# Six places for split weight units, the output bias computed once, and aligned mixer buffers in a hybrid decoder block

## The diff under test

There are six places for split units, and units are split four ahead. Four places stay where they were; the other two lie, for the upper halves, in the memory of `x_sb` (the mixers' result) and, for the lower halves, in that of `rows_sb` (the normed rows), so that their first use waits until these have been stored. The output bias leaves the turns: before turn 0 the gates of all experts are transposed and stacked three times (high, high, low part) and multiplied with the bias rows of all experts, stacked as high, low, high; the result, 512 x 1024, is added to `out` by four DMAs that accumulate. Buffers are aligned to 64 bytes, those of the twins, `wh` and `xh` to 512. In the attention, the copies of the odd blocks of transposed probabilities go from ScalarE to VectorE. In the code for experts with over 128 tokens, not taken here, the bias matmuls are left out too.

```diff
-SPLIT = 4
-AHEAD = SPLIT - 1
+SPLIT = 6
+KEPT = 4
+AHEAD = 4
...
+WIDE = 512
...
-    with nc.sbuf_tensor(name + "_r", shape, F32R) as rounded:
+    with nc.sbuf_tensor(name + "_r", shape, F32R, align_bytes=WIDE) as rounded:
...
-        x_sb = keep("x_sb", [P, NT, D])
+        x_sb, x_sb_r = twins(whole, nc, "x_sb", [P, NT, D])
...
-        rows_sb = keep("rows_sb", [P, NT, D])
+        rows_sb, rows_sb_r = twins(whole, nc, "rows_sb", [P, NT, D])
...
-                    act.activation(pT[:, kt, :], banks[5][:, :], ACT.Copy).then_inc(pT_odd_taken, 1)
...
+                dve.tensor_copy(pT[:, kt, :], banks[4 + j % 2][:, :]).then_inc(pT_taken, 1)
...
+            for part in range(3):
+                sp.dma_start(gain2[32 * part:32 * part + 32, :], b_exp2).then_inc(b2_loaded, 16)
...
-        sel_y = sb("sel_y", [96, P], BF16)
...
+        def high(w):
+            return wh[:, w, :] if w < KEPT else more_high[:, w - KEPT, :]
+
+        def low(w):
+            return wl[:, w, :] if w < KEPT else more_low[:, w - KEPT, :]
+
+        gates3 = hg[:, 0:NT * 3 * NE].rearrange("p (t r e) -> p t r e", t=NT, r=3)
+        gates_T = al[0:96, 0:4, :].rearrange("p a b -> p (a b)")
+        b2_rows = ah[0:96, :, :].rearrange("p a b -> p (a b)")
+        bias_part = [y, hu, sg, hg]
...
         def _(pool):
+            pool.tensor_copy(gates3, tab[:, :, 1, 0:NE].unsqueeze(2).to_broadcast([P, NT, 3, NE])
+                             ).then_inc(gates_then_gather, 1)
...
+            pool.wait_ge(out_begun, 16 * NT)
+            for t in range(NT):
+                pool.wait_ge(b2_copied, 2 * t + 2)
+                pool.dma_start(out_tiles[:, t, :], bias_part[t][:, :], accum_op=ALU.add).then_inc(primed, 16)
+            pool.wait_ge(keys_set, 4)
...
-                act.activation(wh[:, w, :], ring[:, q, :], ACT.Copy).then_inc(wh_set, 1)
+                act.activation(high(w), ring[:, q, :], ACT.Copy).then_inc(wh_set, 1)
...
+            act.wait_ge(b2_loaded, 16 * 3)
+            act.activation(b2_rows, gain2[0:96, :], ACT.Copy).then_inc(b2_high_set, 1)
+            act.wait_ge(b2_ready, 1)
+            act.activation(gates_T, banks[6][0:96, :], ACT.Copy).then_inc(b2_high_set, 1)
+            for j in range(6):
+                copy_output_bias(j)
             for half in range(2):
                 upper_half(xh, half, xT_ready, half + 1, xh_set)
+            for j in range(6, 2 * NT):
+                copy_output_bias(j)
+
+            act.wait_ge(out_begun, 16 * NT)
             for i in range(AHEAD, KD):
                 split_high(0, i, True)
...
-                for i in range(PER_E, PER_E + AHEAD):
+                for i in range(KD + AHEAD + 1, PER_E + AHEAD):
                     split_high(e, i)
...
+            dve.wait_ge(rows_stored, 16 * NT)
             for i in range(2, KD):
                 split_low(0, i, True)
...
+            dve.wait_ge(primed, 16 * (NT + 1))
             clip_gate(0, KD)
...
-                for i in range(PER_E, PER_E + AHEAD):
+                for i in range(KD + AHEAD + 1, PER_E + AHEAD):
                     split_low(e, i)
-                dve.wait_ge(unit_used, number(e, PER_E))
-                select(sel_y, e, sely_set)
...
+            def output_bias(j):
+
+                if j >= 6:
+                    pe.wait_ge(b2_copied, j - 5)
+                pe.matmul(banks[(j + 4) % 6][:, :], gates_T[:, (j // 2) * P:(j // 2 + 1) * P],
+                          b2_rows[:, 512 * (j % 2):512 * (j % 2) + 512], start=True, stop=True).then_inc(b2_ready, 1)
...
-                        pe.wait_ge(sely_set, e)
-                        start_with_bias(4, 2, sel_y, 2 * DE)
...
             slots(0)
+            pe.wait_ge(gates_then_gather, 1)
+            for t in range(NT):
+                last = pe.transpose(banks[6][0:96, t * P:(t + 1) * P],
+                                    gates3[:, t, :, :].rearrange("p r e -> p (r e)"), ident[:, :])
+            last.then_inc(b2_ready, 1)
             pe.wait_ge(slots_taken, 1)
             slots(1)
+            pe.wait_ge(b2_low_set, 2)
+            for j in range(6):
+                output_bias(j)
             pe.wait_ge(gathered, 16)
             transpose_half(xg, 0, xT_ready)
             pe.wait_ge(slots_taken, 2)
             transpose_half(xg, 1, xT_ready)
+            for j in range(6, 2 * NT):
+                output_bias(j)
+            pe.wait_ge(b2_copied, 6)
```

More of the change, by code:

```diff
@@ L103, in keep @@
         def keep(name, shape, dt=F32):
-            return whole.enter_context(nc.sbuf_tensor(name, shape, dt))
+            return whole.enter_context(nc.sbuf_tensor(name, shape, dt, align_bytes=64))
         def sem(name):
@@ L138, in build @@
         bias_stored = sem("bias_stored")
+        b2_loaded = sem("b2_loaded")
         landed = [sem(f"landed{j}") for j in range(RAW)]
@@ L145, in build @@
                w_router, b_router, rows_sb, gain2, bias_mem, bias, table_mem, tables, tab, rk, r_ss, past_part, xn2_rows,
-               rows_stored, b_exp1, b_exp2, out_tiles, out_begun, bias_pieces, bias_stored)
+               rows_stored, b_exp1, b_exp2, out_tiles, out_begun, bias_pieces, bias_stored, b2_loaded)
         with ExitStack() as split:
-            wh = split.enter_context(nc.sbuf_tensor("wh", [P, SPLIT, UW], F32R, align_bytes=512))
-            wl = split.enter_context(nc.sbuf_tensor("wl", [P, SPLIT, UW], F32R))
+            wh = split.enter_context(nc.sbuf_tensor("wh", [P, KEPT, UW], F32R, align_bytes=WIDE))
+            wl = split.enter_context(nc.sbuf_tensor("wl", [P, KEPT, UW], F32R))
             xg = split.enter_context(nc.sbuf_tensor("xg", [P, D], F32))
@@ L171, in mixers @@
            w_router, b_router, rows_sb, gain2, bias_mem, bias, table_mem, tables, tab, rk, r_ss, past_part, xn2_rows,
-           rows_stored, b_exp1, b_exp2, out_tiles, out_begun, bias_pieces, bias_stored):
+           rows_stored, b_exp1, b_exp2, out_tiles, out_begun, bias_pieces, bias_stored, b2_loaded):
     N1, N2, QL, QN, VG, KI = col_of
@@ L175, in sb @@
         def sb(name, shape, dt=F32):
-            return ctx.enter_context(nc.sbuf_tensor(name, shape, dt))
+            return ctx.enter_context(nc.sbuf_tensor(name, shape, dt, align_bytes=64))
         early_w, early_w_high = twins(ctx, nc, "early_w", [P, 2, UW])
@@ L292, in mixers @@
         norm_set = sem("norm_set")
-        pT_ready, pT_even_taken, pT_odd_taken = sem("pT_ready"), sem("pT_even_taken"), sem("pT_odd_taken")
+        pT_ready, pT_taken = sem("pT_ready"), sem("pT_taken")
         o_ready, o_taken = sem("o_ready"), sem("o_taken")
@@ L312, in mixers, with copy_probs @@
         MV = 16
-        def copy_even_probs(dve, i):
+        def copy_probs(dve, i):
             b, g = HALVES[i]
@@ L318, in copy_even_probs @@
                 j = PT_BEFORE[i] + kt
[L319 to L333, removed]
-                    act.activation(pT[:, kt, :], banks[5][:, :], ACT.Copy).then_inc(pT_odd_taken, 1)
-        def wait_for_copy(pe, j):
-            pe.wait_ge(pT_odd_taken if j % 2 else pT_even_taken, j // 2 + 1)
+                dve.wait_ge(pT_ready, j + 1)
+                if i >= 1:
+                    dve.wait_ge(o_ready, i)
+                dve.tensor_copy(pT[:, kt, :], banks[4 + j % 2][:, :]).then_inc(pT_taken, 1)
         def copy_outputs(act, i):
@@ L626, in _ @@
                     out_weights_high(2)
-            copy_odd_probs(act, len(HALVES) - 1)
             act.wait_ge(pT_ready, PT_BEFORE[-1])
@@ L799, in _ @@
                 if i >= 1:
-                    copy_even_probs(dve, i - 1)
+                    copy_probs(dve, i - 1)
             normalise(dve, step, len(HALVES) - 1)
-            copy_even_probs(dve, len(HALVES) - 1)
+            copy_probs(dve, len(HALVES) - 1)
             def merged_lower(c):
@@ L1008, in mix_values @@
                     if j >= 2:
-                        wait_for_copy(pe, j - 2)
+                        pe.wait_ge(pT_taken, j - 1)
                     for h in range(4):
@@ L1017, in mix_values @@
                 for kt in range(b + 1):
-                    wait_for_copy(pe, PT_BEFORE[i] + kt)
+                    pe.wait_ge(pT_taken, PT_BEFORE[i] + kt + 1)
                     last = pe.matmul(banks[6 + g][:, :], kv[:, kt, :], pT[:, kt, :], start=(kt == 0), stop=(kt == b))
@@ L1219, in experts @@
         slot_of = sb("slot_of", [P, NT, TK], U32)
-        xh = ctx.enter_context(nc.sbuf_tensor("xh", [P, KD, P], F32R, align_bytes=512))
+        xh = ctx.enter_context(nc.sbuf_tensor("xh", [P, KD, P], F32R, align_bytes=WIDE))
         xl = sb("xl", [P, KD, P], F32R)
@@ L1228, in experts @@
         turn_mark = sb("turn_mark", [P, 1])
+        more_high = x_sb_r[:, :, :].rearrange("p (w a) n -> p w (a n)", a=2)
+        more_low = rows_sb_r[:, :, :].rearrange("p (w a) n -> p w (a n)", a=2)
+        def high(w):
[6 more added lines that the diff above has]
+        bias_part = [y, hu, sg, hg]
         def token_column(e):
@@ L1242, in scatter @@
```

(62 more changed lines are left out.)

12 lines of the change are left out of this document (4 added, 8 removed).

## The program it belongs to

```python
logits = (xt @ w_router + b_router).astype(jnp.float32)
top_val, top_idx = lax.top_k(logits, TOP_K)
gates = jax.nn.softmax(top_val, axis=-1)
...
def expert_block(args):
    tok, g, e = args
    xb = x_pad[tok]
    hb = xb @ w_exp1[e] + b_exp1[e]
    hg = jnp.minimum(hb[:, :D_EXPERT], SWIGLU_LIMIT)
    hu = jnp.clip(hb[:, D_EXPERT:], -SWIGLU_LIMIT, SWIGLU_LIMIT)
    act = (hu + 1.0) * (hg * jax.nn.sigmoid(SWIGLU_ALPHA * hg))
    y = act @ w_exp2[e] + b_exp2[e]
    return y * g[:, None].astype(y.dtype)
...
x = x + merged @ w_out
x = x + moe(rms_norm(x, norm2_g), w_router, b_router, w_exp1, b_exp1, w_exp2, b_exp2)
```

## Baseline

| what | value |
|---|---|
| time, median of three | 1609.35 us |
| the profiled execution: its time / its span | 1611.71 us / 1610.0 us |
| PE (TensorE) busy | 1531.4 us, 95% |
| PEld (weight loads) busy | 1203.8 us, 75% |
| DVE (VectorE) busy | 1287.6 us, 80% |
| ACT (ScalarE) busy | 997.3 us, 62% |
| POOL (GpSimd) busy | 262.5 us, 16% |
| mean granted TensorE clock | 0.977 |

### One profiled run, no edit

How to read it: one execution, slowest core, us unless ns; L and a number is a source line. 1 busy time by engine, 2 the same in 40 slices (tenths; PEclk the granted TensorE clock), 3 DMA queues, 4 the chain that set the end, 5 groups by cost and what they waited for, 6 DMA issues and landing times.

```text
span 1610.0 us, 20174 instructions
## 1 busy us (share of the span) xinstructions
PE 1531.4 (95%) x6859; PEld 1203.8 (75%) x6860; DVE 1287.6 (80%) x1205; ACT 997.3 (62%) x886; POOL 262.5 (16%) x131
## 2 busy tenths in 40 slices
PE   7999988899599999999999999999999999999994
PEld 4478875458478888788888887888888878888883
DVE  2576044453679999999999999999999999999993
ACT  3524244431267777767777777677767776777672
POOL 0024350200161111111010111211111111111111
PEclk9999999999599999999999999999999999999998
DMA  7112222121669999999999999999999999999990
GB/s 260 53 53 101 73 101 82 39 76 40 263 258 359 371 374 367 354 362 370 366 368 381 376 367 361 370 358 367 365 379 374 365 361 363 364 368 373 378 352 15
DMA packets 98964, 455.93 MB, mean 283 GB/s; under 512 B 15638, under 2 KB 18346, under 8 KB 66074
## 3 DMA queue, kind: packets, MB, share of 16 engines
q1 hardware_dynamic: 88890, 438.74, 71.3%
q0 software_dynamic: 10048, 16.86, 4.2%
HBM read 451.95 MB, written 21.41 MB: 294 GB/s over the span
## 4 chain that ended last, share of the span: by engine, by line
DVE 27%; issue 21%; PE 14%; ACT 8%; DMA 1%; DVEq 0%; ACTq 0%; POOL 0%; SPq 0%; POOLq 0%
DVE wl L1423 21%; ACT wh L1355 7%; PE bank L1551 4%; PE bank L1552 4%; PE bank L1553 4%; DVE hg L1440 3%; DVE sg L1456 2%; DVE xl L1429 2%; DMA ring<-in_w_exp 1%; ACT ah L1364 1%; PE bank L1534 1%; PE bank L1527 0%; PE bank L1561 0%; PE bank L1562 0%; PE bank L1566 0%
## 5 line engine op out<-in xcount | busy, mean ns | idle before, releaser
L1423 DVE TENSOR_TENSOR wl<-ring,wh 128x2048 fp32r<-128x2048 f32 x384 | 856.8, 2286 | 49.9 <-ACT wh L1355 49.9
L1355 ACT ACTIVATE wh<-ring 128x2048 fp32r<-128x2048 f32 x381 | 712.7, 1916 | 71.1 <-PE bank L1553 49.9
L1551 PE MATMUL bank<-wh,xh 128*128 128x512 f32 x1012 | 401.6, 397 | 4.0 <-DVE xl L1429 0.6
L1552 PE MATMUL bank<-wl,xh 128*128 128x512 f32 x1012 | 395.6, 391 | 0.0
L1553 PE MATMUL bank<-wh,xl 128*128 128x512 f32 x1012 | 395.2, 391 | 0.0
L1551 PEld LDWEIGHTS bank<-wh,xh 128*128 128x128 f32 x1012 | 190.6, 188 | 51.6 <-DVE wl L1423 12.3
L1553 PEld LDWEIGHTS bank<-wh,xl 128*128 128x128 f32 x1012 | 190.6, 188 | 40.5
L1552 PEld LDWEIGHTS bank<-wl,xh 128*128 128x128 f32 x1012 | 190.7, 188 | 37.6
L1551 PE MATMUL bank<-wh,ah 128*128 128x512 f32 x512 | 209.6, 409 | 0.5 <-DVE al L1429 0.5
L1553 PE MATMUL bank<-wh,al 128*128 128x512 f32 x512 | 200.3, 391 | 0.0
L1552 PE MATMUL bank<-wl,ah 128*128 128x512 f32 x512 | 200.3, 391 | 0.0
(11 more groups left out here) (258 smaller groups left out, 1554.5 us busy)
## 6 DMA issues: line engine op xcount, KB each, us to landing
ring<-in_w_exp SPq DMA_DIRECT2D x384, 1024.0 KB, 8.7
ring<-in_w_in SPq DMA_DIRECT2D x6, 2048.0 KB, 8.5
x_sb<-in_x SPq DMA_DIRECT2D x8, 512.0 KB, 4.2
ring<-in_w_out SPq DMA_DIRECT2D x2, 2048.0 KB, 9.2
ring<-in_w_proj_a SPq DMA_DIRECT2D x1, 2048.0 KB, 7.5
ring<-in_w_proj_b SPq DMA_DIRECT2D x1, 2048.0 KB, 7.7
xn_rows<-rows_sb SPq DMA_DIRECT2D x4, 512.0 KB, 2.6
out_y<-x_sb SPq DMA_DIRECT2D x4, 512.0 KB, 12.9
```

The source lines that it names most:

```text
L1355: act.activation(wh[:, w, :], ring[:, q, :], ACT.Copy).then_inc(wh_set, 1)
L1423: dve.tensor_tensor(wl[:, w, :], ring[:, q, :], wh[:, w, :].bitcast(F32), ALU.subtract).then_inc(wl_set, 1)
L1551: pe.matmul(bank, high, wh[:, w, cols], start=False, stop=False)
L1552: pe.matmul(bank, high, wl[:, w, cols], start=False, stop=False)
```

## Measured

The kernel now needs 1.4% less time.

The changed kernel takes 1588.2 us (median of four runs, 1586.62 to 1589.16) beside 1609.42 us for the kernel before: a ratio of 0.9863 with a 95% interval of 0.9846 to 0.988, 21 us less. The changed kernel's profiled run was the fastest of its four, so some 4 us of that split belong to these two executions and not to the change.

The account below looks back on a forecast made before the run. The prediction took TensorE to bound the expert turns, with VectorE and DMA close behind. From 1609.35 us it took 23 us for the turns and added 5 us for the rest: 1591 us, range 1580 to 1605.

Parts of the forecast that it names:

- TensorE is first in the turns: Expert stage: TensorE, busy 99.7%, sets the turn, with VectorE at 95% and a DMA share of 0.97 close behind.
- Four ahead takes that wait away: Start of a turn: TensorE's wait for the first unit's lower half, 0.41 us a turn, goes with units split four ahead.
- The size of a turn's gain: Expert turns: 0.6 us for the bias matmuls and 0.41 us of waiting, 0.75 of 1.0 us kept, 23 us over 31 turns.
- The absolute turn, 36.3 us: Expert stage before the change: one expert of twelve units takes about 36.3 us, from 26.4 turns in 960 us.
- the floor of 35.2 us: Expert turn: DMA moves the same bytes, and at its share of 0.97 can't go below near 35.2 us.
- the quarter taken off for the DMA: Expert turn: because of the DMA floor and ScalarE's waits for loads, only 0.75 of the 1.0 us gain was kept.
- What comes once costs 4 us: Before turn 1: computing and storing the replicated bias once, and late units in turn 0, lose 4 us.
- its two reasons: Before turn 1: bias work with four 512 KB stores sharing DMA engines; units five and six waiting for stored x and rows.
- The mixers count for 0 to 1 us: Mixers: the copies of the probabilities moved to VectorE and the alignment were counted as 0 to 1 us.
- The way to slower that was named: Turn 0: stores and waits before the first clip cost some 15 us, turns give 0.3 us each; near 1615 us, slower 0.08.

## Review

### Why the prediction was right, and where it was wrong

**The main cause.** The kernel got faster because an expert turn went from 35.69 to 35.09 us, 18.2 us over 30 turns of the profiled runs, and the stretch up to the routing stage got 10.9 us shorter; 3.4 us were lost before the first scatter and 0.6 us at the end. Most of the turn's gain needs two things together. With the output bias taken out of the turns and the places and the distance left alone (four places, three ahead) a turn took 35.66 us, 0.03 less; with six places and four ahead and the bias left in the turns it took 35.46 us, 0.23 less; with both it is 35.09 us, 0.60 less. In the mixers it was the alignment (5.0 us), the copies moved from ScalarE to VectorE (3.5 us) and, not a gain of the change, a stretch at half clock that the changed kernel's run didn't have (1.7 us).

**TensorE is first in the turns: wrong as a description of the kernel before.** The prediction read TensorE's busy share of 99.7% as the limit and summed what it would no longer do. The limit was a loop: TensorE uses two units and transposes the activation, ScalarE waits for that and starts to split again, VectorE splits seven units, clips, multiplies, splits one, activates, forms the lower half of x, and only then splits the next turn's first unit, for which TensorE waits. One pass, followed in the kernel with the bias taken out and four places kept, took 35.70 us and doesn't contain the second matrix product, from which the bias went: without the bias TensorE just waited 0.40 us longer for that unit (0.81 us a turn instead of 0.41). A pipelined matmul counts as busy for 0.39 us and starts every 0.227 us, so 99.7% busy hid the waits.

**Four ahead takes that wait away: right.** VectorE now splits the next turn's first unit ahead of the activation, TensorE has not waited for a lower half since, and 69% of the last chain is TensorE. It is the order that does it: with six places but three ahead the turn stayed at 35.68 us. The places are the condition: with four places and four ahead the turn was 36.14 us and the kernel took 1620.7 us, since ScalarE waited 102 us in 800 for a place, where before it was 36.5.

**The size of a turn's gain: over-sized, 23 us counted, 18 measured.** The bias was counted with 0.6 us and was 0.43 us of TensorE's time (0.246 for itself, 0.106 and 0.080 at its neighbours); the wait was counted with 0.41 us and gave 0.18 us between the starts of matmuls, as part of the weight load's wait lay beside the tail of the matmuls before it. Together that is 0.61 us, against 1.0. The absolute turn, 36.3 us, was also wrong: the window it was counted in ran past the end of the stage; it is 35.69 us. So was the floor of 35.2 us that the DMA's share of 0.97 was said to set: the measured turn of 35.09 us lies under it, at the same share and at 375 instead of 368 GB/s, and from 35.69 us the same working gives 34.6 us, which was not reached. So the quarter taken off for the DMA, 0.25 us a turn, had no ground in a limit that was met; ScalarE did wait longer for loads (43.2 us in 800 instead of 7.4), but TensorE no longer waited for VectorE.

**What comes once costs 4 us: right in size, one of its two reasons wrong.** The stretch before the first scatter grew by 3.4 us. With the bias put back into the turns it was 92.0 us, as before, so all but 0.2 us is the one-time bias in this order of work: the four accumulating stores took up to 24 us to land beside the first weights, ScalarE waited 3 us for each of three units, VectorE came late to the first clip, and TensorE waited 5.8 us for it instead of 2.7. The waits for stored x and rows, in two places' memory, cost nothing. With the same stores, six places and three ahead the stretch was 92.3 us, with a stretch at half clock in it that was 3.4 us shorter, so 3 us is what these traces show and not a fixed price of the bias.

**The mixers count for 0 to 1 us: wrong, they gave 10.9.** This is the largest miss, and it had the opposite sign of the turn's. About 5.0 us are the alignment: the products of rounded halves start every 227 ns instead of every 231 to 237, which is 4.2 us in the 672 of them between 87 and 253 us and 0.8 us in the 192 of the output projection; with the alignment alone the kernel took 1604.8 us instead of 1610.4. 3.5 us are the copies of the probabilities: with them alone it took 1604.9 us, and VectorE's wait for exponentials fell from 19.7 to 11.2 us. 1.7 us are a stretch of 3.4 us at half clock, at 310.8 us, which the profiled run of the kernel before had and that of no other kernel; that part is luck of the two runs and not the change. The remaining 0.7 us are spread over the start of the kernel and the score products, and no run isolates them.

So 1591 us against 1588.2 us is close because 5 us too much in the turns stood against some 10 us too little in the mixers, not because each term was right. The way to slower that was named, the stores in front of the first clip holding up turn 0 by 15 us, did occur with a fifth of that size.

The Trainium skill, "TensorE: Matmul & The Clock Gate", section "Why this matters for your kernels", says that matmuls with few rows, each in its own group of 32, run side by side with starts up to 4 ns apart. The trace agrees: the four matmuls of the hidden bias (the first matrix's, 3 rows each), which stay in the turns, start 3.4 ns apart, and it is 0.32 us from the first of them to the first weight matmul. The two of the output bias, over 96 rows each, cost 0.43 us a turn with what their neighbours lost.

### What to carry to other kernels

Where two engines are both above 95% busy, look for the loop between them before adding up what one of them saves: follow one turn's first instruction back to the last turn's, and don't count on what isn't on that way (0.43 us of bias matmuls taken out gave 0.03 us a turn here). Splitting further ahead moves work across the wait that closes such a loop, and needs places for it: four weren't enough for four ahead, six were, and five weren't run. With the places alone or the distance alone the turn stayed at 35.7 us or grew to 36.1. When a diff changes buffers' addresses, compare start-to-start distances of matmuls in stages where TensorE is back to back: 4 to 10 ns apiece were 5 us here.

### What the runs showed of the hardware

The alignment of SBUF buffers changed the distance of back-to-back fp32r matmuls over 512 columns at full clock: 231 to 237 ns before, 226 to 227 ns with 64 and 512 bytes. The Trainium skill, "SBUF — State Buffer", section "Operand start alignment", asks that an operand start at a multiple of its element's size, 4 bytes for fp32; that is a rule of what is allowed, which no run here tests, and what was measured is a matter of speed. Which buffer's address matters, and how many bytes are enough, no run here tells; the turns, whose weight halves ran at 227 ns in all kernels, didn't gain.

Four accumulating stores of 512 KB that are issued within 2 us land one after the other, after 10.9, 15.3, 19.8 and 24.4 us, each counted from its own issue; the plain load of a 1 MB unit between 425 and 465 us takes 13.9 us beside them, and 6.5 us where the stores are left out.
